# Adding the second accumulator in the fetch, in the last stage of a mixture-of-experts block

**Profiler page.** One profiled execution on the slowest core, in us unless ns is written; L12 is line 12 of the kernel. 1 busy time (PEld: TensorE's weight loads), 2 busy tenths in 40 slices (PEclk: granted clock), 3 DMA queues, 4 the chain that ended last, 5 costly groups with the idle time before them and its releaser, 6 DMA issues.

```text
span 2644.3 us, 50979 instructions
## 1 busy us (share of the span) xinstructions
PE 2598.9 (98%) x11816; PEld 2141.1 (81%) x11817; DVE 1771.2 (67%) x2561; ACT 1234.8 (47%) x1753; POOL 1321.0 (50%) x1090
## 2 busy tenths in 40 slices
PE   7999999999999999998999999999999999999998
PEld 6888888888888888876888888888888888888886
DVE  5544565556555555678777877777777767767758
ACT  3233332232333233326665665666666655656633
POOL 3000002220122002368887887778878777777753
PEclk9999999999999999998999999999999999999999
DMA  7223423442344334538988988889898878888888
GB/s 294 96 95 103 149 98 112 152 151 99 115 134 144 122 102 127 191 122 267 284 257 243 295 275 242 261 220 279 253 278 249 276 211 243 254 231 235 240 246 295
DMA packets 183231, 531.32 MB, mean 201 GB/s; under 512 B 37498, under 2 KB 55724, under 8 KB 183184
## 3 DMA queue, kind: packets, MB, share of 16 engines
q1 hardware_dynamic: 97664, 350.71, 36.7%
q0 software_dynamic: 65008, 162.14, 26.1%
q10 hardware_dynamic: 20512, 17.89, 2.2%
HBM read 435.34 MB, written 125.53 MB: 212 GB/s over the span
## 4 chain that ended last, share of the span: by engine, by line
PE 50%; DMA 2%; DVE 1%; issue 1%; DVEq 0%; POOL 0%; ACT 0%; ACTq 0%; POOLq 0%; SPq 0%; PEldq 0%
PE ps_gu L1896 11%; PE ps_gu L1894 11%; PE ps_gu L1895 11%; PE ps_y L1896 5%; PE ps_y L1895 5%; PE ps_y L1894 5%; PE ps_h L1950 1%; DMA expert_raw<-acc_odd 0%; DMA acc_odd<-outs_home,sidx 0%; DVE expert_lo L2118 0%; DMA out<-acc_tile 0%; DMA rows_home<-h_dram,gidx 0%; POOL rows_home L1819 0%; DVE expert_raw L2223 0%; DMA first_pad<-h_dram 0%
## 5 line engine op out<-in xcount | busy, mean ns | idle before, releaser
L1819 POOL DMA_INDIRECT rows_home<-h_dram,gidx x648 | 819.2, 1264 | 197.5 <-issue 196.6
L2118 DVE TENSOR_TENSOR expert_lo<-expert_raw,expert_hi 128x1024 f32 (+1 forms) x390 | 459.9, 1220 | 131.6 <-ACT expert_hi L1982 128.4
L1894 PE MATMUL ps_gu<-expert_hi,xl 128*128 (+1 forms) x1352 | 528.3, 391 | 11.7 <-DVE xl L2134 7.3
L1896 PE MATMUL ps_gu<-expert_hi,xh 128*128 (+1 forms) x1352 | 528.1, 391 | 0.0
L1895 PE MATMUL ps_gu<-expert_lo,xh 128*128 (+1 forms) x1352 | 527.6, 390 | 0.0
L1213 DVE TENSOR_TENSOR ul<-rows_home,uh 128x1024 fp32r<-128x1024 f32 x185 | 226.7, 1225 | 409.8 <-ACT uh L959 405.8
L131 POOL TENSOR_SCALAR rstd<-mean 128x1 f32<-128x1 f32 x29 | 7.4, 254 | 848.0 <-ACT junk L978 847.7
L1982 ACT ACTIVATE expert_hi<-expert_raw 128x1024 f32 (+1 forms) x390 | 391.5, 1053 | 36.5 <-issue 36.0
L662 PE MATMUL ps_t<-hh,ul 128*128 128x512 f32 x1024 | 401.9, 392 | 3.8 <-DVE hl L1451 3.8
L663 PE MATMUL ps_t<-hl,uh 128*128 128x512 f32 x1024 | 399.3, 390 | 0.0
L664 PE MATMUL ps_t<-hh,uh 128*128 128x512 f32 x1024 | 399.2, 390 | 0.0
(11 more groups left out here) (414 smaller groups left out, 3983.7 us busy)
## 6 DMA issues: line engine op xcount, KB each, us to landing
expert_raw<-experts SPq DMA_DIRECT2D x396, 512.0 KB, 5.8
rows_home<-units SPq DMA_DIRECT2D x190, 512.0 KB, 3.2
rows_home<-h_dram,gidx POOLq DMA_INDIRECT x656
h_dram<-outs_home ACTq DMA_DIRECT2D x17, 512.0 KB
acc<-x SPq DMA_DIRECT2D x4, 2048.0 KB, 8.6
expert_raw<-acc_odd SPq DMA_DIRECT2D x16, 512.0 KB, 8.0
expert_raw<-x POOLq DMA_DIRECT2D x14, 512.0 KB, 4.1
acc_odd<-outs_home POOLq DMA_DIRECT2D x13, 512.0 KB, 13.0
```

What stands on the lines that cost most here:

```text
L1819: nc.gpsimd.indirect_dma_start(xs[s][:, g * DQ:(g + 1) * DQ], None, h2_quarters, bass.IndirectOffsetOnAxis(ap=gidx[s][:, g:g + 1], axis=0) ...
L1894: nc.tensor.matmul(out_, sl, vh, start=first, stop=False)
L1896: return nc.tensor.matmul(out_, sh, vh, start=False, stop=last)
L2118: V.tensor_tensor(l_, raw[:, p, :], h_, ALU.subtract).then_inc(piece_ready, 1)
```

**Starting point.**

- median of 3 runs: 2645.34 us (2644.95 to 2646.46)
- profiled execution, its span: 2646.03 us, 2644.3 us
- PE, DVE, ACT, POOL busy: 98%, 67%, 47%, 50%
- q1 hardware_dynamic: 350.71 MB, 36.7% of 16 engines' span
- q0 software_dynamic: 162.14 MB, 26.1% of 16 engines' span
- accumulator fetch `expert_raw<-acc_odd`, 512 KB: 8.0 us median from issue to landing

**Task.**

```
h = rmsnorm(x); proj = h @ w_in                  # token mixers, gated and merged into x
x = x + merged @ w_o
h2 = rmsnorm(x)                                  # 2048 tokens x 1024
shared = (silu(h2 @ s_gate) * (h2 @ s_up)) @ s_down
routed = routed_experts(h2, ...)                 # 64 experts, top 8, hidden 256
x = x + shared + routed
return rmsnorm(x) * g_final
```

**Modification.** The second accumulator is no longer fetched into a buffer of its own: GpSimd issues its fetch with an addition into the tile's home, once the even part is there. The sums on VectorE are gone, and squares and `add_shared` wait for the adding fetch. The buffers make thirteen homes. SyncE fetches nine even parts ahead of the end of the last scatter; GpSimd issues the first nine adds ahead of the first root, and the others behind stores. For the last tile VectorE multiplies by the final weights while ScalarE squares, and only a multiplication by the root is left after it.

```diff
+ADD_BEHIND = {0: (9, 10, 11, 12), 2: (13,), 3: (14,), 4: (15,)}
-TILES = 7
-ODDS = 4
+TILES = 13
+EARLY = 9
+EVENS = 7
+ODDS = 8
...
-        tile_acc = [raw[:, 0, :], raw[:, 1, :]] + [sb(f"acc_tile{k}", [P, D]) for k in range(3)] + [y[0], y[1]]
-        tile_odd = [raw[:, 2 + k, :] for k in range(ODDS)]
+        tile_acc = [raw[:, p, :] for p in range(PIECES)] + [sb(f"acc_tile{k}", [P, D]) for k in range(3)] + [
+            y[0], y[1], xs[0], xs[1]]
...
             def load_even(t):
                 k = t % TILES
                 if t >= TILES:
-                    sp.wait_ge(tile_out[k], t // TILES * 16)
-                sp.dma_start(tile_acc[k][:, :], acc_tiles[0][FINAL[t][0]]).then_inc(tile_in[k], 16)
-
-            def load_odd(t):
-                k = t % ODDS
-                if t >= ODDS:
-                    sp.wait_ge(z_summed, t - ODDS + 1)
-                sp.dma_start(tile_odd[k][:, :], acc_tiles[1][FINAL[t][0]]).then_inc(odd_in[k], 16)
-
-            for t in range(3):
+                    sp.wait_ge(tile_out[k], 16)
+                if t >= EVENS:
+                    sp.wait_ge(tile_in[t % EVENS], t // EVENS * 16)
+                sp.dma_start(tile_acc[k][:, :], acc_tiles[0][FINAL[t][0]]).then_inc(tile_in[t % EVENS], 16)
+
+            for t in range(EARLY):
                 load_even(t)
             sp.wait_ge(y_out[1], n * 16 + 16)
             carry(sp, marks)
-            for t in range(3):
-                load_odd(t)
-            for t in range(3, NT):
+            for t in range(EARLY, EARLY + 2):
                 load_even(t)
-                load_odd(t)
+            sp.wait_ge(xs_turned, n * 2 + AHEAD)
+            carry(sp, marks)
+            for t in range(EARLY + 2, NT):
+                load_even(t)
...
+            def add_odd(t):
+
+                k = t % TILES
+                pool.wait_ge(tile_in[t % EVENS], t // EVENS * 16 + 16)
+                if t >= ODDS:
+                    pool.wait_ge(odd_in[t % ODDS], t // ODDS * 16)
+                carry(pool, marks)
+                pool.dma_start(tile_acc[k][:, :], acc_tiles[1][FINAL[t][0]], accum_op=ALU.add).then_inc(odd_in[t % ODDS], 16)
 
             pool.drain()
-            for t in range(NT - 2):
-                if FINAL[t][1] is None:
-                    continue
+            pool.wait_ge(y_out[1], n * 16 + 16)
+            carry(pool, marks)
+            for t in range(EARLY):
+                add_odd(t)
+            for u in range(NSH - 2):
+                t = POS[u]
                 tile_root(t)
...
+                for f in ADD_BEHIND.get(u, ()):
+                    add_odd(f)
...
                 if FINAL[t][1] is None:
-                    act.wait_ge(z_summed, t + 1)
+                    act.wait_ge(odd_in[t % ODDS], (t // ODDS + 1) * 16)
...
             def add_shared(t):
 
                 s, k = t % 2, POS[t] % TILES
-                dve.drain()
+                dve.wait_ge(odd_in[POS[t] % ODDS], (POS[t] // ODDS + 1) * 16)
...
-            sum_tile(NT - 1)
             add_eps(NT - 3)
             add_shared(NSH - 2)
             scale(NT - 3)
             for h in range(2):
                 add_half(h)
             add_eps(NT - 2)
+            dve.drain()
+            V.tensor_tensor(xt[0][:, :], tile_acc[(NT - 1) % TILES][:, :], gfin[:, :], ALU.mult
+)
+            dve.drain()
             dve.wait_ge(z_mean, NT + 1)
...
             scale(NT - 2)
+            dve.wait_ge(z_rstd, NT)
             for h in range(2):
-                scale(NT - 1, slice(h * (D // 2), (h + 1) * (D // 2)))
+                half = slice(h * (D // 2), (h + 1) * (D // 2))
+                V.tensor_scalar(xt[1][:, half], xt[0][:, half], rstd[:, 1:2], None, ALU.mult).then_inc(z_normed, 1)
```

More of the change, by code:

```diff
@@ L1713, in mixture @@
         rows_in = [sem(f"rows_in{s}") for s in range(2)]
-        tile_in = [sem(f"tile_in{k}") for k in range(TILES)]
+        tile_in = [sem(f"tile_in{k}") for k in range(EVENS)]
         odd_in = [sem(f"odd_in{k}") for k in range(ODDS)]
-        z_summed = sem("z_summed")
-        tile_out = [sem(f"tile_out{k}") for k in range(TILES)]
+        tile_out = [sem(f"tile_out{k}") for k in range(NT - TILES)]
+        rest_out = sem("rest_out")
         last_out = sem("last_out")
@@ L1807, in _ @@
                 sp.wait_ge(z_normed, NT + h)
-                sp.dma_start(out_tiles[FINAL[NT - 1][0]][:, half], tile_acc[(NT - 1) % TILES][:, half]
-                             ).then_inc(last_out, 16)
+                sp.dma_start(out_tiles[FINAL[NT - 1][0]][:, half], xt[1][:, half]).then_inc(last_out, 16)
             sp.wait_ge(last_out, 48)
@@ L1869, in store @@
                 carry(pool, marks)
-                pool.dma_start(out_tiles[FINAL[t][0]], tile_acc[k][:, :]).then_inc(tile_out[k], 16)
-            pool.drain()
-            for t in range(NT - 2):
-                if FINAL[t][1] is None:
-                    continue
+                pool.dma_start(out_tiles[FINAL[t][0]], tile_acc[k][:, :]).then_inc(
+                    tile_out[k] if t < NT - TILES else rest_out, 16)
+            def add_odd(t):
[5 more added lines that the diff above has]
+                pool.dma_start(tile_acc[k][:, :], acc_tiles[1][FINAL[t][0]], accum_op=ALU.add).then_inc(odd_in[t % ODDS], 16)
+            pool.drain()
+            pool.wait_ge(y_out[1], n * 16 + 16)
[4 more added lines that the diff above has]
+                t = POS[u]
                 tile_root(t)
@@ L1882, in _ @@
                     store(t + 1)
+                for f in ADD_BEHIND.get(u, ()):
+                    add_odd(f)
             tile_root(NT - 2)
             tile_root(NT - 1)
-            for k in range(TILES):
-                pool.wait_ge(tile_out[k], len(range(k, NT - 2, TILES)) * 16)
+            for k in range(NT - TILES):
+                pool.wait_ge(tile_out[k], 16)
+            pool.wait_ge(rest_out, (TILES - 2) * 16)
         @block.tensor
@@ L2211, in add_half @@
                 acc_half = tile_acc[t % TILES][:, half]
+                dve.wait_ge(odd_in[t % ODDS], (t // ODDS + 1) * 16)
                 dve.wait_ge(down_done, n * 2 + (NSH + 1 + h))
@@ L2238, in _ @@
                     x_turn(n * 2 + (t + 3), (t + 3) % 2, n * 64 + ((t + 3) // 2 + 1) * 64)
[L2239 to L2242, removed]
                 if t >= 2:
                     add_shared(t - 2)
-                if t - 2 in PLAIN_AFTER:
-                    sum_tile(POS[t - 2] + 1)
                 if 3 <= t <= LATE:
@@ L2250, in _ @@
                         scale(POS[t - 3] + 1)
-                if t == LATE:
-                    sum_tile(POS[t - 1])
                 if LATE <= t < NSH - 1:
```

**Effect.** Run time went up by 0.8%.

The change made the kernel slower by 0.8%: 2669.12 us median (2664.37 to 2674.88, 6 runs) against 2648.22 us of the kernel before in the same runs, ratio 1.008 (95% interval 1.0065 to 1.0095), some 21 us. The profiled execution took 2670.28 us, its span is 2668.6 us. In the trace 5.9 us of the difference arise ahead of the changed stage, where both kernels do the same: the last scatter is issued at 2555.89 us against 2550.01 us. From there to the end it is 112.7 us against 94.3 us, 18.4 us more, and that is what is to be explained.

What follows compares the result with a forecast made beforehand. It took TensorE to set the pace until the final two tiles, with the DMA engines full. About 6 us less at the end against a stall of about 1.5 us at the start gave 2640.0 us, between 2635 and 2649.

Steps and rivals of the forecast that it cites:

- 6 us less at the end: Last two tiles: earlier hidden rows, a shorter TensorE wait, no slow matmuls and cheaper last scaling, together about 6 us less.
- 1.5 us more at the start: Start of the last stage: ScalarE's squares of the first two tiles wait for their adds, stalling TensorE about 1.5 us.
- 12 us of DMA time: Last stage, DMA engines full: sixteen adding fetches were to need some 12 us more DMA time.
- hardly more later: After the first two tiles: hardly any further TensorE stall, since 13 homes let the fetches run ahead.
- the price of an add: DMA queues: 2.23 us per 512 KB on the software queue against 1.45 us on the hardware queue.
- The prediction's condition for a slower outcome: Adding fetch costs twice a plain one, squares wait tile after tile: TensorE stalls 15 us or more, time about 2654 us.
- the wait of 3.93 us: At the end, TensorE's wait for VectorE's low half of the hidden rows was to shrink to under one us.
- the slow matmuls of the last tile: At the end, TensorE's matmuls of 0.63 us were expected gone with the long gap, about 2 us.
- The last scaling: Last tile's scaling in halves, 1.41 us: cheaper by about 0.7 us, with about 0.3 us put back by the early product.

**Why the prediction was wrong.**

It forecast 2640.0 us (2635 to 2649), a little faster; measured were 2669.12 us, ratio 1.008. Its terms, 6 us less at the end and 1.5 us more at the start, make 2640.8 us; of the 12 us of DMA time that it worked out for the adds, only that stall of 1.5 us went into the sum.

- The main cause: a fetch that adds in SBUF holds the DMA engines twice as long as a plain one. With only the addition left out of the sixteen fetches, in the same place and queue, the kernel took 2655.71 us, ratio 1.0031 instead of 1.008, 13 us less. In a second order (five adds ahead of the first root instead of nine, the others in pairs behind the stores, later even fetches held until the second add had landed, and GpSimd's drain moved away) the same edit was worth 15 us (2674.78 to 2658.46 us). In windows of 5 us with nearly the whole DMA in that queue, adding fetches moved 1.05 MB and plain ones 2.03 MB.
- The step that failed first is the start of the stage: it was sized at a stall of about 1.5 us, "hardly more later", since thirteen homes let the fetches run ahead. TensorE waited 13.10 us for the chain behind the second tile's add, then 7.43 us behind an input load, and ran at half clock after both (granted clock 0.50 from 2589.0 to 2592.5 us and from 2615.5 to 2620.0 us); the four tiles around these waits took 24.3 us more than before. With plain fetches the second wait was gone and the first still 10.93 us, so in this order the price made all of the second wait and some 2 us of the first.
- The term that was mis-sized is the price of an add: 2.23 against 1.45 us per 512 KB, from the shares of the two queues over the whole span, where the software queue's is a mean over gathers, scatters and stores. An adding packet of 4 KB took 0.327 us (32 packets in 65.4% of 16 engines' microsecond), so 128 of them on 16 engines take 2.6 us, and a plain fetch, at half of it, 1.3 us: by this estimate 21 us more DMA time for sixteen tiles, and not 12. Of it 13 to 15 us showed in the kernel's time.
- Missed altogether: the other transfers pay, too. The inputs of the later shared tiles come in packets of 512 bytes, with a few of 4 bytes 5440 for five tiles, 68 a tile on each of 16 engines. The last quarter of the load behind the second wait landed 22.48 us after its issue, 0.33 us for each of the load's packets, the time of an adding packet; before, no quarter took longer than 8.4 us. In 8 us of that load 402 packets of the inputs' queue passed beside 415 of the software queue, so a small packet waited for about one large one each. The Trainium skill, "DMA: Bandwidth & Descriptors", section "Queues, rings and completion order", says that a DMA engine goes round the queues that have work and takes a whole packet, typically 9 to 17 descriptors, from one before it switches. The turns agree with these numbers; their length doesn't, if a record of the trace is one descriptor: a quarter of the load has 17 records on each engine and a fetch of 512 KB 9, and turns of such lengths would not give equal counts. Here the turn is one record.
- The prediction's condition for a slower outcome, an adding fetch at twice the price, was met, and TensorE's waits were 20.5 us, within its "15 us or more". But its time, 2654 us, was too low, and the squares didn't wait tile after tile: the first wait was theirs, the second the input load's.
- Right in sum: the end. The last two intervals between the transposes of hidden rows, with what follows to the end of the span, fell from 31.54 to 25.58 us, that is by 6.0 us, as summed; the wait of 3.93 us and the slow matmuls of the last tile went. One term of it was wrong: behind the last matmul nothing was won. The last scaling fell from 1.41 to 0.88 us, but from the last matmul's end to the end of the span it is 8.4 us against 7.8. That the sum still came out at 6 us is luck to that extent.
- Open: some 8 us of the loss stay with plain fetches. In the order of the change they lie ahead of the third tile's rows (a stall of 10.93 us), where GpSimd's first fetch came 4 us after SyncE had seen the scatter land. In the other order, with these fetches in time, the first stall was 2.04 us, and an input load cost 6.81 us later: 96 of its packets passed beside 99 of GpSimd's queue and 96 of SyncE's even fetches. Before, both accumulators were fetched through SyncE's queue; the change puts one of them on GpSimd's, beside the stores, so that an input load can stand beside two full bulk queues at once. That, or thirteen homes that let too many fetches run at once, would explain it; neither was tried by itself.

**What to carry to other kernels.**

Fold an addition into a transfer only where DMA time is spare: here it took 20 us of work from a VectorE that didn't set the pace, and put as much on DMA engines that were already full. Price a transfer by packets of its own kind in a window where it is alone, not by the mean share of its queue. And when a bulk transfer becomes slower, look at the small-packet loads beside it: here they waited for it packet by packet, and for two bulk queues when both had work.

**What the runs showed of the hardware that was not expected.**

- An adding fetch of DRAM into SBUF moves 210 GB/s where a plain one of the same queue moves 406.
- In these runs GpSimd's drain waited for the transfers that GpSimd had issued. With a drain ahead of the first add, the add went out 15.1 us after the last scatter's issue, 4 us after SyncE had seen that scatter land, and 4.5 us after the software queue's last packet; with the drain moved to the start of the expert loop, 10.5 and 11.0 us after the scatter's issue. A drain put behind nine adds let GpSimd go on 4.2 us after the software queue's last packet, 21 us after the next operation's input was there; one behind five adds, 4.1 us after that queue's last packet and 10.5 us after the input.
- DMA queues take turns record by record: with the addition kept in the second order, 213 packets of the software queue, 210 of the even fetches and 213 of an input load passed between 2605 and 2611 us. The ratio isn't always one to one: in the kernel before, 301 packets of the input's queue passed beside 138 of SyncE's between 2572 and 2574 us.
- TensorE's matmuls of 0.39 us in the records took 0.63 us, at a granted clock of 0.50, for some 4 to 5 us after waits of 13.10 and 7.43 us; the intervals between transposes that follow were 10.36 and 10.78 us instead of 8.41, so a stall cost some 2 us more than its length.
